# The input projection of a hybrid attention layer: new tokens interleaved with the first prompt tile, constants later, heads rounded one chunk sooner

## The chip, the cores and the metric

The kernel runs on one core of a Trainium2 chip. The metric is the device time of one execution in microseconds; lower is better. A few runs of a kernel agree within about 0.4%.

## The reference, cut to what matters

One layer over a prompt of 1024 rows and 8 new tokens (one for each of 8 sequences with a paged past of 4096 rows). The stage that the change touches computes the projection of all these rows and, for the new tokens, the scores of the second head group against its cached keys:

```python
p = rms_norm(x, g_attn) @ w_in                 # 1024 -> 2840 columns
q = rope(rms_norm(q, g_q), pos)                # 8 heads of 64
k = rope(rms_norm(kv[:, :, :, 0], g_k), pos)   # 3 x 2 heads of 64
nsa_rows, win_rows, sb_rows = ...              # outputs of the layer, and inputs of its attention
z = einsum('bthd,bshd->bhts', q_sb_s, k_cache) * 64 ** -0.5   # 8 sequences x 32 pages x 128 rows
```

Everything behind it (compression of rows, attention, output projection, feed-forward) is the same in both kernels.

## The kernel before, in words

`project` is one block in which five engines run their own instruction lists and meet through semaphores. The rows are cut into nine tiles: tile 0 holds the 8 new tokens, tiles 1 to 8 hold 128 prompt rows each. The 2840 columns are cut into six chunks (`COLS`), the new tokens' q for the cached keys first; the fourth chunk (c = 3) has 280 columns, the others 512. For each tile TensorE turns x (L341), multiplies it with each chunk of `w_in_sb` (L382, eight k-steps into one of four banks of `pp`), ScalarE saves the chunk scaled by the row's 1/rms into `proj_sb` (L303), squares the heads (`qk_squares`, L317 and L319) and takes the root; VectorE does norm and rotation in `rotate` (L411 to L442, ending in `roped`). TensorE turns the heads (`head_transposes`, L361), ScalarE rounds them (`round_turned`, L287), VectorE keeps the rest (`save_turned`, L459), and ScalarE's queue stores both parts (`store_turned`, L278) and the rows (`store_rows`, L266 to L269).

In the same time 256 key pages (256 KB each) stream in: SyncE loads them into six buffers (`key_page`, L189), POOL multiplies each with the new tokens' q (`multiply`, L234, into four product buffers), and VectorE sums each product (`reduce`, L391). The order of these reduces among VectorE's other work is written out by the table `PAGES` (pages of a tile in groups); a `rotate` carries some pages between its steps. SyncE's list holds all loads of the stage in one order: the x tiles (`load`, L178), the weights (L195), the page table, the constants (head norm weights broadcast to all partitions in 14 small transfers, L200 and L203, and the rotation tables, L204 and L205), then the q rows and the pages, which start once the new tokens' q has been stored by ScalarE (`sbq_stored`). The x tile of a later step is loaded between pages. The stage ends when all stores have landed; SyncE's last instructions wait for them, and the next stage begins at L594.

Of the kernel before, what the change touches and what calls it, by code (L numbers as in the profile page):

```python
# [29 lines left out]
NB = 8  # L30
# [74 lines left out]
def project(nc, io, g):  # L105
# [3 lines left out]
    with ExitStack() as ctx:  # L109
# [31 lines left out]
        qb = sb("sb_q_rows", [P, 2, 512])  # L141
        sbq = qb[0:NB, 1, :]
# [13 lines left out]
        multiplied, reduced, rounded = map(sem, ("keys_multiplied", "keys_reduced", "turned_rounded"))  # L156
# [8 lines left out]
        PAGES = [(0, 0, 0, 8)] + [(8, 7, 8, 8)] * TILES  # L165
        FIRST = [[sum(map(sum, PAGES[:n])) + sum(PAGES[n][:k]) for k in range(5)] for n in range(NTILE)]
        pages = lambda n, k: range(FIRST[n][k], FIRST[n][k + 1])

        with nc.Block() as block:
            @block.sync  # L170
            def _(eng):
# [18 lines left out]

                load(0)
                eng.dma_start(gat[:, :], io["g_attn"].rearrange("a (k p) -> p (a k)", p=P), allow_slow_non_contiguous=True).then_inc(gat_loaded, 16)
                wv = io["w_in"][0].rearrange("(k p) n -> p k n", p=P)
                for c, (a, b) in enumerate(COLS):
                    eng.dma_start(w[:, :, a:b], wv[:, :, a:b]).then_inc(w_loaded[c], 16)  # L195
                    if c == 2:
                        load(1)
                eng.dma_start(table[:, :], io["page_table"].rearrange("b (o n) -> o (b n)", o=1)).then_inc(table_loaded, 16)
                for h in range(8):
                    eng.dma_start(gqk[:, h, :], io["g_q"][0].partition_broadcast(P)).then_inc(c_loaded, 16)  # L200
                for r in range(3):
                    for j in range(2):
                        eng.dma_start(gqk[:, 8 + 2 * r + j, :], io["g_k"][0, r].partition_broadcast(P)).then_inc(c_loaded, 16)  # L203
                eng.dma_start(rot[:, 0], io["c_rot"][TILES].rearrange("p (a e) -> p a e", a=2)).then_inc(c_loaded, 16)  # L204
                eng.dma_start(rot[:, 1:NTILE], io["c_rot"][0:TILES].rearrange("n p (a e) -> p n a e", a=2)).then_inc(c_loaded, 16)  # L205
                eng.wait_ge(table_loaded, 16)
                eng.wait_ge(sbq_stored, 16)
                for n in range(NTILE):
                    for m in pages(n, 0):
                        key_page(m)  # L210
                    if n + 2 < NTILE:
                        load(n + 2)
                    for k in (1, 2, 3):
                        for m in pages(n, k):
                            key_page(m)
# [24 lines left out]
            def _(eng):  # L240
# [12 lines left out]
                def store_rows(n):  # L253
# [14 lines left out]
                    eng.wait_ge(proj_saved, 6 * n + 6)  # L268
# [21 lines left out]
                square(0)  # L290
                for n in range(NTILE):
                    R, u = rows(n), n % 2
                    if n + 1 < NTILE:
                        square(n + 1)
                    for c, (a, b) in enumerate(COLS):
                        if n >= 2 and c == 0:
# [3 lines left out]
                        if c == 0:  # L300
                            eng.wait_ge(x_rstd, n + 1)
                        eng.wait_ge(proj_done, 6 * n + c + 1)
                        eng.activation(pj[0:R, u, a:b], pp[0:R, (6 * n + c) % 4, 0:b - a], ACT.Copy, scale=ss[0:R, u, 1:2]).then_inc(proj_saved, 1)  # L303
                        if n == 0 and c == 0:
                            eng.drain()
                            eng.activation(sbq, pj[0:R, u, SBQ0:SBK0], ACT.Copy, scale=SCALE).then_inc(sbq_scaled, 1)
                            eng.wait_ge(sbq_scaled, 1)
                            eng.dma_start(io["sbq_s"], sbq).then_inc(sbq_stored, 16)
                        if n >= 2 and c in (3, 4):
                            round_turned(n - 1, (0, 1) if c == 3 else (2, 3))  # L310
                        if n >= 1 and c == 3:
                            store_rows(n - 1)
# [2060 lines left out]
```

## Time and profile before

| | |
|---|---|
| median of 3 runs (lowest to highest) | 2556.6 us (2553.5 to 2563.56) |
| profiled execution: its time | 2565.99 us |
| profiled execution: its span | 2564.4 us |
| busy, share of the span: PE, DVE, ACT, POOL | 89%, 47%, 31%, 28% |
| projection stage | from the start to about 446 us |
| POOL's page products: first start to last end | 55.5 to 425.0 us |

The page of the profile lists groups of instructions by line, with busy time, mean time, and the idle time before them with what ended it. A view by engine in order of time merges neighbours of one line and gives the start, the length, the count and, in brackets, the idle time before and its releaser. A view by stretch gives each engine's busy time there, the granted clock of TensorE, the mean busy share of the 16 DMA engines and what they moved. PE is TensorE, PEld its weight loads, DVE VectorE, ACT ScalarE, SP SyncE; a q behind the name means a DMA issue on that engine's queue. One fp32 matmul of this stage shows as two records.

### The profile page before, as it was taken

Reading aid. Unit: us, or ns where it says so; the run is one execution under the profiler, and the core shown is the slowest. Engines: PE = TensorE matmul, PEld = TensorE weight load, DVE = VectorE, ACT = ScalarE, POOL = GpSimd, SP = SyncE. Lnnn points to the kernel's source line nnn. Section 1 sums busy time; section 2 is a strip of 40 time slices with the busy share of each in tenths; the row PEclk is TensorE's granted clock in tenths of the full one; section 3 lists DMA queues with packets and bytes.
Section 4 is the critical chain, followed back from the end, with each engine's and each line's share of the span. In section 5 each row is a group of like instructions: output and inputs, shape, how many; then the busy total and the mean of one; then the engine's idle time right before and its main releaser. Section 6 shows DMA issues by size and latency. Waiting matters only on the chain. (4 is left out here: it accounts for less than half of the span.)

```text
span 2564.4 us, 44988 instructions
## 1 busy us (share of the span) xinstructions
PE 2274.3 (89%) x13982; PEld 1856.0 (72%) x13982; DVE 1213.3 (47%) x1851; ACT 798.7 (31%) x1362; POOL 712.9 (28%) x780
## 2 busy tenths in 40 slices
PE   8999994798886768899899889697999999999998
PEld 2444442698883457677766677486999999999998
DVE  1778775233333246566566666663111111145554
ACT  2122221233330035545455555322111111133332
POOL 1998985565523512122122211000000000000000
PEclk9999997599998879878789999898999999999999
DMA  7688886644448463555265523322111111122200
GB/s 261 204 263 266 253 260 207 148 123 115 113 99 245 89 168 105 145 139 138 80 165 145 136 92 99 110 81 91 46 49 45 45 49 45 46 74 75 73 32 26
DMA packets 322185, 317.03 MB, mean 124 GB/s; under 512 B 132354, under 2 KB 230060, under 8 KB 321668
## 3 DMA queue, kind: packets, MB, share of 16 engines
q1 hardware_dynamic: 255124, 240.17, 31.6%
q0 software_dynamic: 18448, 46.72, 7.5%
q10 hardware_dynamic: 48432, 27.93, 3.9%
q8 instruction: 88, 1.44, 0.2%
q14 instruction: 93, 0.76, 0.1%
HBM read 283.00 MB, written 36.44 MB: 125 GB/s over the span
## 5 line engine op out<-in xcount | busy, mean ns | idle before, releaser
L234 POOL TENSOR_TENSOR key_products<-key_pages,sb_q_rows 128x512 f32<-128x512 f32 x256 | 341.0, 1373 | 83.4 <-DMA key_pages<-in_cache_sb_kv 54.9
L382 PE MATMUL pp<-w_in_sb,xT_sb 128*128 128x512 f32 (+3 forms) x864 | 357.8, 575 | 6.3 <-DMA w_in_sb<-in_w_in 6.3
L2084 PE MATMUL pg<-h_turned_hi,w_gu_hi 128*128 128x344 f32 x1056 | 338.2, 320 | 9.9 <-DVE h_turned_lo L2132 9.9
L2086 PE MATMUL pg<-h_turned_hi,w_gu_lo 128*128 128x344 f32 x1056 | 338.1, 320 | 0.0
L2085 PE MATMUL pg<-h_turned_lo,w_gu_hi 128*128 128x344 f32 x1056 | 337.9, 320 | 0.0
L382 PEld LDWEIGHTS pp<-w_in_sb,xT_sb 128*128 128x128 f32 (+1 forms) x864 | 157.5, 184 | 197.4 <-issue 190.2
L2195 POOL DMA_DIRECT2D out_y_prompt<-y_rows x32 | 17.5, 546 | 905.3 <-DVE y_rows L2253 905.3
L1012 POOL TENSOR_SCALAR late<-late 128x128 f32<-128x128 f32 (+3 forms) x64 | 105.3, 1645 | 525.5 <-DVE late L1259 525.4
L2127 DVE TENSOR_TENSOR w_gu_lo<-late,w_gu_hi 128x512 fp32r<-128x512 f32 x88 | 60.9, 692 | 401.9 <-ACT w_gu_hi L2097 401.9
L2213 PE MATMUL py<-w_down_hi,act_hi 128*128 128x256 f32 x704 | 202.6, 288 | 16.6 <-DVE w_down_lo L2270 16.6
L2084 PEld LDWEIGHTS pg<-h_turned_hi,w_gu_hi 128*128 128x128 f32 x1056 | 199.4, 189 | 10.3 <-issue 9.7
L2215 PE MATMUL py<-w_down_hi,act_lo 128*128 128x256 f32 x704 | 202.0, 287 | 0.0
L2214 PE MATMUL py<-w_down_lo,act_hi 128*128 128x256 f32 x704 | 202.0, 287 | 0.0
L2086 PEld LDWEIGHTS pg<-h_turned_hi,w_gu_lo 128*128 128x128 f32 x1056 | 199.4, 189 | 0.0
L543 POOL DMA_DIRECT2D late<-in_cache_nsa_kv x256 | 156.8, 617 | 152.3 <-issue 152.0
L2085 PEld LDWEIGHTS pg<-h_turned_lo,w_gu_hi 128*128 128x128 f32 x1056 | 199.1, 189 | 0.0
L391 DVE TENSOR_REDUCE z_all<-key_products 128x8 f32<-128x512 f32 x256 | 168.5, 681 | 63.5 <-POOL key_products L234 63.4
L2097 ACT ACTIVATE w_gu_hi<-late 128x512 fp32r<-128x512 f32 x88 | 55.7, 633 | 416.1 <-PE pg L2086 410.0
L1255 DVE TENSOR_REDUCE minus_max<-scores 128x1 f32<-128x63 f32 (+4 forms) x192 | 104.1, 542 | 169.8 <-PE scores L1052 150.0
L686 PE MATMUL ph_c<-rows_turned_hi,w_cmp_hi 128*128 128x256 f32 (+1 forms) x544 | 171.0, 314 | 6.2 <-DVE rows_turned_lo L740 6.2
L740 DVE TENSOR_TENSOR rows_turned_lo<-px_c,rows_turned_hi 128x512 fp32r<-128x512 f32 x132 | 90.9, 691 | 173.0 <-ACT rows_turned_hi L800 173.0
L2265 DVE TENSOR_TENSOR act_lo<-swiglu_act,act_hi 128x1408 fp32r<-128x1408 f32 (+1 forms) x72 | 105.9, 1471 | 139.1 <-ACT act_hi L2237 139.1
(297 smaller groups left out, 4757.2 us busy)
## 6 DMA issues: line engine op xcount, KB each, us to landing
key_pages<-in_cache_sb_kv SPq DMA_DIRECT2D x256, 256.0 KB, 3.1
late<-in_cache_sb_kv SPq DMA_DIRECT2D x256, 256.0 KB, 3.0
late<-in_w_gate_up SPq DMA_DIRECT2D x88, 256.0 KB, 2.9
late<-in_cache_nsa_kv POOLq DMA_DIRECT2D x256, 64.0 KB, 2.6
late<-in_cache_nsa_kv SPq DMA_DIRECT2D x256, 64.0 KB, 2.5
late<-in_w_down SPq DMA_DIRECT2D x4, 2816.0 KB, 11.1
w_in_sb<-in_w_in SPq DMA_DIRECT2D x5, 2048.0 KB, 17.3
scratch_T_hi<-turned_hi ACTq DMA_DIRECT2D x8, 896.0 KB
```

The lines of the kernel that those rows point to most:

```text
L234: eng.tensor_tensor(prod[:, m % PR], kr[:, m % KR], qb[:, b % 2], ALU.mult).then_inc(multiplied, 1)
L382: mm = eng.matmul(pp[0:R, m % 4, 0:b - a], xT[:, u, k, 0:R], w[:, k, a:b], start=(k == 0), stop=(k == KT - 1))
L391: eng.tensor_reduce(zd[:, b, :, NPAGE - 1 - p], prod[:, m % PR].rearrange("p (h d) -> p h d", h=NH), AX.X, ALU.add).then_inc(reduced, 1)
L543: eng.dma_start(pg[half:half + 64, h, i // 2, :, r, :], rows).then_inc(rows_loaded[who][h], 16)
L686: eng.matmul(out, w1_hi[:, kk, half, j, :], hi, start=(m == 0), stop=False)
L2084: eng.matmul(pg[:, e, c, 0:CW], w_hi[:, h, j, :], hT_hi[:, k, cols], start=k == 0, stop=False)
L2085: eng.matmul(pg[:, e, c, 0:CW], w_hi[:, h, j, :], hT_lo[:, k, cols], start=False, stop=False)
L2086: mm = eng.matmul(pg[:, e, c, 0:CW], w_lo[:, h, j, :], hT_hi[:, k, cols], start=False, stop=k == KT - 1)
L2213: eng.matmul(out, a_hi[:, h, j, :], wd_hi[:, f, :], start=f == 0, stop=False)
L2214: eng.matmul(out, a_hi[:, h, j, :], wd_lo[:, f, :], start=False, stop=False)
L2215: mm = eng.matmul(out, a_lo[:, h, j, :], wd_hi[:, f, :], start=False, stop=f == NF - 1)
L2265: eng.tensor_tensor(lo, src, hi.bitcast(F32), ALU.subtract).then_inc(a_lo_done, 1)
```

## The change

Tile 0 and tile 1 are interleaved chunk by chunk. For tile 0 the eight k-steps of a chunk go to four column groups (k mod 4), each into its own 32 rows of `pp`; VectorE then adds the four partial results into `proj_sb` (`sum_sample`), and ScalarE scales that in place. `at` gives the new order of the chunks in the banks. The heads are squared, and their root taken, after the fourth chunk of a tile (c = 3) and not after the sixth; the head transposes of the tile before stand at chunks 1 and 2 and not at 4 and 5, and the rounding at chunks 0 and 1. SyncE loads the first three chunks of the weights, then pages, with the last three chunks behind pages 2, 5 and 8, the constants behind page 9, and x tile n behind page 10 or page `FIRST[n - 1][1]`. VectorE's order is written out anew with other `PAGES`; the last six pages are reduced after the last heads. In ScalarE's list `square(n + 1)` stands ahead of the saves of tile n, as before.

```diff
-        PAGES = [(0, 0, 0, 8)] + [(8, 7, 8, 8)] * TILES
+        PAGES = [(4, 6, 5, 5, 3), (0, 0, 0, 8, 5), (4, 0, 0, 8, 6)] + [(6, 5, 8, 8, 6)] * (TILES - 3)
+        PAGES.append((8, 6, 9, 8, NPG - sum(map(sum, PAGES)) - 31))
+        at = lambda n, c: 2 * c + n if n < 2 else 6 * n + c
...
+                load_w(0)
+                load(1)
                 eng.dma_start(table[:, :], io["page_table"].rearrange("b (o n) -> o (b n)", o=1)).then_inc(table_loaded, 16)
+                load_w(1)
+                load_w(2)
                 eng.wait_ge(table_loaded, 16)
                 eng.wait_ge(sbq_stored, 16)
+                for m in range(NPG):
+                    key_page(m)
+                    if m in (2, 5, 8):
+                        load_w(m // 3 + 3)
+                    if m == 9:
+                        load_constants()
+                    for n in range(2, NTILE):
+                        if m == (10 if n == 2 else FIRST[n - 1][1]):
+                            load(n)
...
+                square(0)
+                save(0, 0)
+                square(1)
+                save(1, 0)
+                for c in range(1, 6):
+                    save(0, c)
+                    save(1, c)
+                    if c == 3:
+                        square_heads(0)
+                        root_heads(0)
+                square(2)
+                square_heads(1)
+                store_rows(0)
+                root_heads(1)
+                for n in range(2, NTILE):
+                    if n + 1 < NTILE:
+                        square(n + 1)
+                    for c in range(6):
+                        save(n, c)
+                        if n == 2:
+                            if c == 0:
+                                store_turned(0)
+                            if c in (2, 3):
+                                round_turned(1, (0, 1) if c == 2 else (2, 3))
+                            if c == 4:
+                                store_rows(1)
+                        else:
+                            if c in (0, 1):
+                                round_turned(n - 1, (0, 1) if c == 0 else (2, 3))
+                            if c == 4:
+                                store_rows(n - 1)
+                        if c == 3:
+                            square_heads(n)
+                            root_heads(n)
+                        if c == 5:
+                            store_turned(n - 1)
...
+                    for k in range(KT):
+                        if n == 0:
+                            r0 = 32 * (k % 4)
+                            mm = eng.matmul(pp[r0:r0 + NB, m % 4, 0:b - a], xTs[:, k, :], w[:, k, a:b], start=k < 4, stop=k >= 4)
...
+                for c in range(6):
+                    product(0, c)
+                    if c == 0:
+                        x_transposes(1)
+                    if c == 5:
+                        x_transposes(2)
+                    product(1, c)
+                for n in range(2, NTILE):
+                    for c in range(6):
+                        if n == 2:
+                            if c == 1:
+                                head_transposes(0, range(4))
+                            if c in (3, 4):
+                                head_transposes(1, (0, 1) if c == 3 else (2, 3))
+                        elif c in (1, 2):
+                            head_transposes(n - 1, (0, 1) if c == 1 else (2, 3))
                         if c == 4 and n + 1 < NTILE:
                             x_transposes(n + 1)
...
+                def sum_sample(c):
+                    (a, b), bank = COLS[c], at(0, c) % 4
+                    out = pj[0:NB, 0, a:b]
+                    eng.wait_ge(proj_done, at(0, c) + 1)
+                    eng.tensor_copy(out, pp[0:NB, bank, 0:b - a])
+                    for r in range(1, 4):
+                        eng.drain()
+                        ins = eng.tensor_tensor(out, pp[32 * r:32 * r + NB, bank, 0:b - a], out, ALU.add)
+                    ins.then_inc(summed, 1)
                 save_xT(0)
                 row_rstd(0)
+                sum_sample(0)
+                save_xT(1)
+                row_rstd(1)
+                sum_sample(1)
+                reduce_all(0, 0)
+                sum_sample(2)
+                reduce_all(0, 1)
+                sum_sample(3)
+                reduce_all(0, 2)
+                sum_sample(4)
+                rotate(0)
+                sum_sample(5)
+                save_xT(2)
+                reduce_all(0, 4)
+                save_turned(0, range(4))
+                rotate(1)
+                save_turned(1, (0, 1))
+                reduce_all(1, 4)
+                save_turned(1, (2, 3))
+                reduce_all(2, 0)
+                save_xT(3)
+                rotate(2)
+                reduce_all(2, 4)
+                for n in range(3, NTILE):
+                    reduce_all(n, 0)
+                    save_turned(n - 1, (0, 1))
+                    reduce_all(n, 1)
+                    save_turned(n - 1, (2, 3))
+                    reduce_all(n, 2)
                     if n + 1 < NTILE:
                         save_xT(n + 1)
                     rotate(n)
+                    if n < TILES:
+                        reduce_all(n, 4)
                 save_turned(TILES, range(4))
+                reduce_all(TILES, 4)
```

## Rows read from the trace of the kernel before

**Rows 1.** SyncE in order of time (start us, us, engine, line, operation).
```profile
37.80 5.09 SPq L205 DMA_DIRECT2D rot_sb<-c_rot  x1
...
48.66 0.43 SPq L185 DMA_DIRECT2D sb_q_rows<-scratch_sbq_s  x1
...
50.11 0.35 SPq L189 DMA_DIRECT2D key_pages<-in_cache_sb_kv  x1
...
446.09 0.34 SPq L594 DMA_DIRECT2D pe_rows<-in_pe_cmp_k  x1
```

**Rows 2.** Busy us (x count): length, PE, PEld, DVE, ACT, POOL; clock, DMA share, GB/s.
```profile
350.00:400.00 50.00, 47.30 (x132) 23.76 (x131) 37.53 (x53) 10.27 (x23) 46.22 (x36) 0.97 0.77 248
```

**Rows 3.** TensorE in order of time.
```profile
12.36 26.15 PE L382 MATMUL pp<-w_in_sb,xT_sb 128*8 128x512 f32 x64 [6.31 <-DMA w_in_sb<-in_w_in]
...
135.00 1.44 PE L361 MATMUL pt<-ident,proj_sb 128*128 128x128 f32 x6 [2.67 <-DVE turned_lo L459]
...
2482.85 2.77 PE L2220 MATMUL py<-late,swiglu_act 128*8 128x256 f32 x44
```

**Rows 4.** POOL in order of time.
```profile
55.50 47.12 POOL L234 TENSOR_TENSOR key_products<-key_pages,sb_q_rows 128x512 f32<-128x512 f32 x35 [54.90 <-DMA key_pages<-in_cache_sb_kv]
...
115.48 31.57 POOL L234 TENSOR_TENSOR key_products<-key_pages,sb_q_rows 128x512 f32<-128x512 f32 x25 [1.69 <-DVE z_all L391]
...
421.63 3.34 POOL L234 TENSOR_TENSOR key_products<-key_pages,sb_q_rows 128x512 f32<-128x512 f32 x2 [1.16 <-DVE z_all L391]
```

**Rows 5.** VectorE in order of time.
```profile
101.22 1.09 DVE L411 TENSOR_REDUCE head_ss<-qk_squares 128x14 f32<-128x896 f32 x1 [2.55 <-ACT qk_squares L319]
...
116.02 1.67 DVE L442 TENSOR_TENSOR roped<-rot_a,qk_squares 128x896 f32<-128x896 f32 x1
...
117.62 3.16 DVE L391 TENSOR_REDUCE z_all<-key_products 128x8 f32<-128x512 f32 x5
...
121.32 0.69 DVE L391 TENSOR_REDUCE z_all<-key_products 128x8 f32<-128x512 f32 x1 [0.54 <-POOL key_products L234]
...
161.09 1.68 DVE L442 TENSOR_TENSOR roped<-rot_a,qk_squares 128x896 f32<-128x896 f32 x1
...
428.50 1.09 DVE L442 TENSOR_TENSOR roped<-rot_a,qk_squares 128x896 f32<-128x896 f32 x1
```

**Rows 6.** ScalarE in order of time.
```profile
25.64 0.66 ACT L303 ACTIVATE proj_sb<-pp,ss_sb 8x512 f32<-8x512 f32 x1
...
27.04 0.58 ACTq L308 DMA_DIRECT2D scratch_sbq_s<-sb_q_rows  x1
...
74.20 0.69 ACT L303 ACTIVATE proj_sb<-pp,ss_sb 128x512 f32<-128x512 f32 x1 [6.18 <-PE pp L382]
...
102.99 1.06 ACT L245 ACTIVATE squares_sb<-x_sb 128x1024 f32<-128x1024 f32 x1 [0.34 <-issue]
...
104.21 0.29 ACT L251 ACTIVATE ss_sb<-ss_sb,eps 128x1 f32<-128x1 f32 x1
```

**Rows 7.** Groups by line and shape, first 520 us (x count | busy us, mean ns | idle before).
```profile
L399 DVE TENSOR_TENSOR xT_sb<-px,g_attn_col 128x512 f32<-128x512 f32 x16 | 10.2, 681 | 29.8 <-PE px L341 29.8
```

**Rows 8.** TensorE's weight loads in order of time.
```profile
14.87 0.14 PEld L382 LDWEIGHTS pp<-w_in_sb,xT_sb 128*8 128x8 f32 x1 [0.72 <-issue]
```

**Rows 9.** DMA queues, 30.5 to 31 us (queue, kind: packets, MB, share of 16 engines).
```profile
q10 hardware_dynamic: 16, 0.02, 9.4%
```

**Rows 10.** Busy time in 2 us stretches; the last three columns as in rows 2.
```profile
34.00:36.00 2.00, 2.00 (x9) 0.65 (x8) 0.00 (x0) 0.68 (x1) 0.00 (x0) 1.00 1.05 391
...
40.00:42.00 2.00, 2.00 (x6) 0.36 (x4) 0.42 (x1) 0.00 (x0) 0.00 (x0) 1.00 0.08 20
...
440.00:442.00 2.00, 0.00 (x0) 0.00 (x0) 0.00 (x0) 0.00 (x0) 0.00 (x0) 0.50 1.04 291
```

**Rows 11.** DMA issues of the first 100 us (x count, KB each, median us to landing).
```profile
rot_sb<-c_rot SPq DMA_DIRECT2D x1, 512.0 KB, 15.0
```

**Rows 12.** The x tiles between 60 and 130 us, from issue to landing.
```profile
DMA to landing us min/median/max: 4.3/4.3/4.3
```

More of the change, by code:

```diff
@@ L155, in project @@
         turned, turned_saved, sbq_scaled, sbq_stored = map(sem, ("turned", "turned_saved", "sbq_scaled", "sbq_stored"))
-        multiplied, reduced, rounded = map(sem, ("keys_multiplied", "keys_reduced", "turned_rounded"))
+        multiplied, reduced, rounded, summed = map(sem, ("keys_multiplied", "keys_reduced", "turned_rounded", "sample_summed"))
         PARTS = ([(0, 4, SCALE)], [(0, 2, 1.0), (2, 4, SCALE)], [(0, 2, SCALE), (2, 4, 1.0)], [(0, 2, 1.0)])
@@ L288, in round_turned, with save @@
                         ins.then_inc(rounded, 1)
[L290 to L296, printed above, removed]
+                def save(n, c):
+                    R, u, (a, b) = rows(n), n % 2, COLS[c]
+                    if c == 0:
+                        if n >= 2:
                             eng.wait_ge(sb_stored, 16 * (n - 1))
@@ L362, in head_transposes, with product @@
                         mm.then_inc(turned, 1)
-                for n in range(NTILE):
-                    R, u = rows(n), n % 2
-                    x_transposes(n) if n == 0 else None
-                    for c, (a, b) in enumerate(COLS):
-                        m = 6 * n + c
-                        if c == 0:
-                            eng.wait_ge(x_ready, 2 * n + 2)
+                def product(n, c):
+                    R, u, (a, b), m = rows(n), n % 2, COLS[c], at(n, c)
+                    if c == 0:
+                        eng.wait_ge(x_ready, 2 * n + 2)
+                    if n == 0:
+                        eng.wait_ge(w_loaded[c], 16)
+                    if m >= 4:
+                        eng.wait_ge(proj_saved, m - 3)
+                    for k in range(KT):
+                        if n == 0:
+                            r0 = 32 * (k % 4)
+                            mm = eng.matmul(pp[r0:r0 + NB, m % 4, 0:b - a], xTs[:, k, :], w[:, k, a:b], start=k < 4, stop=k >= 4)
+                        else:
+                            mm = eng.matmul(pp[0:R, m % 4, 0:b - a], xT[:, u, k, 0:R], w[:, k, a:b], start=(k == 0), stop=(k == KT - 1))
+                    mm.then_inc(proj_done, 1)
@@ L381, in _ @@
-                        for k in range(KT):
-                            mm = eng.matmul(pp[0:R, m % 4, 0:b - a], xT[:, u, k, 0:R], w[:, k, a:b], start=(k == 0), stop=(k == KT - 1))
-                        mm.then_inc(proj_done, 1)
+                        product(n, c)
                 head_transposes(TILES, range(4))
@@ L463, in _, with reduce_all @@
                 eng.wait_ge(gat_loaded, 16)
+                def reduce_all(n, k):
+                    for m in pages(n, k):
+                        reduce(m)
+                def sum_sample(c):
[4 more added lines that the diff above has]
+                    for r in range(1, 4):
+                        eng.drain()
+                        ins = eng.tensor_tensor(out, pp[32 * r:32 * r + NB, bank, 0:b - a], out, ALU.add)
+                    ins.then_inc(summed, 1)
@@ L464, in _ @@
                 save_xT(0)
                 row_rstd(0)
-                for n in range(NTILE):
-                    for k in (0, 1):
-                        for m in pages(n, k):
-                            reduce(m)
+                sum_sample(0)
[7 more added lines that the diff above has]
+                reduce_all(0, 2)
@@ L470, in _ @@
                     if n + 1 < NTILE:
                         save_xT(n + 1)
-                    if n >= 1:
-                        save_turned(n - 1, (0, 1))
-                    for m in pages(n, 2):
-                        reduce(m)
-                    if n >= 1:
-                        save_turned(n - 1, (2, 3))
                     rotate(n)
+                    if n < TILES:
+                        reduce_all(n, 4)
                 save_turned(TILES, range(4))
+                reduce_all(TILES, 4)
```

83 lines of the change are left out of this document (36 added, 47 removed).

## The prediction

> **What bounds the kernel now.** Only the projection stage changes; I read that stage and take the rest, from 446.1 us on [rows 1], as it is. I read the engine totals of a steady stretch first, then TensorE, POOL and VectorE in order of time, then ScalarE and the queue of SyncE, and last the landings. In the steady stretch POOL is busy 46.2 of 50 us beside TensorE's 47.3 [rows 2], so their shares do not say which is the bound. The order of time says more. TensorE waits 2.67 us in a tile for VectorE's turned_lo [rows 3], and VectorE gets there only behind the key pages, which come from POOL one in about 1.26 us (25 in 31.57) [rows 4]. The loop goes TensorE, ScalarE, VectorE, POOL, TensorE; it turns in 45.1 us (the end of rotate(1), 117.7, to that of rotate(2), 162.8) [rows 5] and takes 31 pages along. All 256 pages must go through it: POOL begins them at 55.5 and ends at 425.0 [rows 4]. The matmuls of the projection are one lane, the pages are the other, and both are nearly full.
>
> The sum is made against the profiled execution: 2564.4 us span, 2566.0 with what lies around it. That is 9.4 us above the median of the runs, 2556.6; a difference is carried over to the median as it is.
>
> **The matmuls of the new tokens.** A chunk of 512 columns takes 6.87 us (6.18 of waiting and 0.69 of saving) [rows 6], the 280-column one 280/512 of it, 3.8, so tile 0 takes 38.1 us of TensorE. The kernel already runs four column groups of 8 rows in its last stage: 44 records, 22 matmuls of 256 columns, in 2.77 us [rows 3]. At half of 0.86 each they would take 9.4 us one after another, so grouping is worth 3.4 times, and tile 0 falls to about 11.2: 27 us less work on TensorE. In its place each chunk gets four VectorE operations on PSUM (a copy, three adds). The nearest row is 0.68 for 512 columns out of PSUM [rows 7], so 3 us a chunk with the drains, 18 in all, and they stand in VectorE's order ahead of all that follows. The Trainium skill speaks against the change here: "TensorEngine Tiling (Array Packing)", section Performance Considerations, says that packing speeds up TensorE but not the emptying of PSUM, which can then become the limit. Without that rule tile 0 would give 27 us, by it 27 - 18 = 9; both lie inside the range below, and what follows goes by the rows.
>
> **The start.** TensorE begins at 12.36, when the first chunk of w_in is there [rows 3]. Its first weight loads are 0.86 apart (0.14 and 0.72 of waiting) [rows 8], half the pace of a steady chunk (6.87 over 16 records), so product(0,0) ends near 15.9; sum 18.9. ScalarE needs 1.4 from its save to the store of the new tokens' q (25.64 to 27.04) [rows 6]: 20.4. That store, issued at 27.04, moved its packets from 30.5 to 31 [rows 9], so 4.3 to its landing: 24.7. SyncE waits for it, issues the q broadcast, and 1.45 later the first page (48.66 to 50.11) [rows 1]; with some 3 to land, POOL starts at 29, not at 55.5. Product(1,0) waits for save_xT(1), 2 x 0.68: 20.3. TensorE has slack here: six chunks of 2 + 6.9 end near 70, with a wait for x tile 2.
>
> **The page stream.** The queue carries 391 GB/s [rows 10]. w1, w2 and x tile 1, 4.7 MB, land by 24.4. Up to page 9 follow 5.3 MB of weights, ten pages and a q broadcast, 8.2 MB: 21 us, 22.5 with the late issue of the first pages: 47. Then come the constants. Before, the weights ended at 38.1 by the same rate; then the queue moved 20 GB/s [rows 10], and the last constant, issued at 37.8 [rows 1], landed 15.0 later [rows 11], 14.7 us behind the weights. Before, nobody needed the queue then, as POOL had no page yet. Now page 10 stands behind it: 62. Bounds: 0 if pages pass the constants, 15 if not. I take 15, because before the q broadcast was issued only at 48.66 [rows 1], that is, SyncE itself was held. POOL lies idle for 13 us.
>
> **To the end of rotate(1).** VectorE's order is written out: pages 10 to 14, sum 4, rotate(0) with five pages, sum 5, save_xT(2). Pages: 62 to 69.2; sum: 72.2. Rotate(1) takes 16.5 with eight pages (101.22 to 117.7) and a reduce 0.63 (3.16 for five) [rows 5], so rotate(0) takes 14.6: 86.8. Sum 5 and save_xT, 4.4: 91.2. Only then may TensorE start tile 2; it has waited some 20 us. Chunk 0, 6.9 and 1.7 for a slow start as in [rows 8]: 99.8. The transposes of tile 0 and their saves, for which VectorE waits, 2 (estimate from 1.44 for six transposes [rows 3]): 101.8. Rotate(1): 118.3. Before: 117.7. But 31 pages are reduced by then, where it was 8 + 31 = 39.
>
> **The new wait.** ScalarE has square(3) ahead of save(2,0), and square(3) needs x tile 3. SyncE issues that load behind page 40, which waits for product 34, which waits for reduce 30, the last one inside rotate(1). So from 116.6: product 1.4, page and load issued 1.5 (as from 48.66 to 50.11), landing 4.3 [rows 12], square 1.5 (102.99 to 104.50) [rows 6], three saves 2.2, first rounding 0.7 (taken as a save): 128.2. Until then save_turned(1) cannot run; VectorE stands still for 10 us, and so does POOL, four products ahead. TensorE, whose banks wait for these saves, stops at the fifth chunk. In later tiles the load is issued five pages ahead of VectorE's need; I find 2 us of wait for VectorE, which POOL's four buffers hide (price if not: 2 a tile, 10 in all).
>
> From 128.2: save 1.4; four waiting reduces 2.5; page 35 at 133; save 1.1; four pages 5; save_xT 1.4; rotate(2) 17: it ends at 157, less the overlap of POOL's run ahead, some 1.5: 155.5, with 48 pages reduced.
>
> **The steady tiles.** Now 33 pages go with a tile. TensorE needs 38.1 and 22 transposes at 0.24: 43.4 at most. Heads rounded a chunk sooner take the waits between VectorE and TensorE out of the loop, so POOL alone sets the pace. It made 35 pages in 47.12 with one rotate among them and no wait [rows 4]; 33 would be 47.12 - 2 x 1.23 = 44.7, and the slower 1.26 beside save_turned adds 0.8: 45.5. Upper bound, if the old loop stays: 45.1 + 2 x 1.23 = 47.5; lower 44.7. Five periods, and one with 37 pages (50.5), are 278 us; rotate(8) ends at 433.5. Before: 429.6 [rows 5].
>
> **The tail.** Before, 16.5 us lie between rotate(8) and the next stage [rows 1, 5], filled by transposes and the stores of the turned heads. That stays, and z's 1.05 MB, so far written earlier, goes beside these stores, as six pages are reduced last: at 291 GB/s [rows 10] 3.6, less 1.3 in which the queue had room: 2.3. The stage ends at 452.3, not 446.1.
>
> Sum: +6 us: 2572 for a profiled execution, **2563** on the median.
>
> **The rivals.** (1) The constants don't hold the pages. For it: at 20 GB/s most of the queue was free. Against: SyncE was held too. Page 10 then comes at 48 and rotate(1) ends some 11 sooner (the sums then wait for TensorE): 2552. (2) Faster: TensorE's 27 us get through, because POOL is not the limit in the steady tiles and the lost pages are caught up; it decides if a page costs under 1.15 us there. For it: spans on POOL are rough. Against: VectorE waits 0.54 for POOL before a reduce [rows 5]. Time: 2556.6 - 27, about 2530. (3) Slower: the wait for the x tile bites in each tile, because rotate leaves POOL fewer than two products in hand, and the period stays at 47.5. Price 5 x 2 for the wait and 6 x 2 for the period: +28, down to +17 with part of it: about 2580. (4) The change doesn't do what it says: the column groups don't overlap. Tile 0 stays at 38, TensorE ends tiles 0 and 1 near 97, tile 2 starts some 7 later: 2570. The 2.77 us speak against it.
>
> **How the numbers follow.** My sum 0.53, rival 1 0.17, rival 2 0.12, rival 3 0.15, rival 4 0.03. 0.5% is 12.8 us, about what a measurement of this kernel can tell from no change. Faster: rival 2 and a little of rival 1, 0.14. Slower: rival 3 and the upper end of my sum, 0.21. Same: 0.65. Range: the sum with its period between 44.7 and 47.5 (-5, +12) and rival 1 (-11) give 2552 to 2575; I take 2545 to 2579, to rival 3 above, and below for both gains together.
>
> **What would show it.** Right: POOL's first product near 29, and a gap of some 13 us after page 9; TensorE idle for some 20 us before tile 2; VectorE and POOL still for 10 us after rotate(1) while ScalarE waits for an x tile; periods of 45 to 46 with 33 pages. Wrong: pages that land between the constants, a tile 2 that starts before 80, periods under 44.

## The result and the profile after

| | before | after |
|---|---|---|
| median (lowest to highest) | 2555.1 us (2553.1 to 2563.6) | 2587.9 us (2573.3 to 2589.7) |
| ratio after/before, 95% interval | | 1.011 [1.007, 1.015] |
| profiled execution: span | 2564.4 us | 2585.0 us |
| first load of the next stage | 446.1 us | 477.0 us |

The change makes the kernel slower by 33 us on the median. The forecast was 2563, with 2579 as its upper end. The projection stage alone ends 30.9 us later; the two profiled spans differ by 20.6. Most of the difference lies in the attention behind it, from SyncE's load of tri to that of g_out, which took 697 us in the one execution and 689 in the other. The 19 to 25 runs of the kernel before that go with each batch of experiments lie between 2545 and 2584 us, wider apart than the 0.4% of a few runs. So the stage's end is the finer measure, and I use it below; between kernels the time follows it to about 9 us.

POOL's products after the change, in order of time; in brackets how long POOL stood before the row, and for whom:

```profile
28.13 1.26 POOL L245 TENSOR_TENSOR key_products<-key_pages,sb_q_rows 128x512 f32<-128x512 f32 x1 [27.53 <-DMA key_pages<-in_cache_sb_kv]
...
36.51 3.72 POOL L245 TENSOR_TENSOR key_products<-key_pages,sb_q_rows 128x512 f32<-128x512 f32 x3 [4.37 <-DVE z_all L455]
...
51.77 1.26 POOL L245 TENSOR_TENSOR key_products<-key_pages,sb_q_rows 128x512 f32<-128x512 f32 x1 [3.57 <-DMA key_pages<-in_cache_sb_kv]
70.70 1.26 POOL L245 TENSOR_TENSOR key_products<-key_pages,sb_q_rows 128x512 f32<-128x512 f32 x1 [17.67 <-DMA key_pages<-in_cache_sb_kv]
...
99.67 3.72 POOL L245 TENSOR_TENSOR key_products<-key_pages,sb_q_rows 128x512 f32<-128x512 f32 x3 [7.15 <-DVE z_all L455]
112.49 2.94 POOL L245 TENSOR_TENSOR key_products<-key_pages,sb_q_rows 128x512 f32<-128x512 f32 x2 [9.10 <-DVE z_all L455]
...
139.32 20.91 POOL L245 TENSOR_TENSOR key_products<-key_pages,sb_q_rows 128x512 f32<-128x512 f32 x15 [11.08 <-DVE z_all L455]
...
200.03 6.64 POOL L245 TENSOR_TENSOR key_products<-key_pages,sb_q_rows 128x512 f32<-128x512 f32 x4 [1.16 <-DVE z_all L455]
208.36 8.25 POOL L245 TENSOR_TENSOR key_products<-key_pages,sb_q_rows 128x512 f32<-128x512 f32 x6 [1.69 <-DVE z_all L455]
```

POOL starts 27 us sooner than in [rows 4], and then stands: 4.4 us for page 3, 17.7 for page 10, and 7.2, 9.1 and 11.1 for VectorE, whose list stands at sum 5 and save_xT(2), at tile 0's transposes and at tile 1's rounded heads. The first of these rows names VectorE, but the fourth product needs no reduce, as there are four product buffers: page 3, issued at 29.24 behind a chunk of the weights, landed 7.2 us later. In e5 and s1 the same wait is put down to the page. From 28 to 164 us it makes 52 products in 136 us; before, it made 74 in the 108 us from 55 to 163. That is what rotate(2) shows, the first point that lies at nearly the same time in both kernels (164.1, before 162.8): by its end 48 pages are reduced, before it was 70. At before's pace of 1.43 us a page (186 pages in 266.8 us from there to rotate(8)) 22 pages are 31.5 us, and six of them, 8.6, are pushed into the tail. The steady tiles run at 1.455 a page (202 in 293.9), so the slope is nearly the old one: **by this account the loss is a debt of pages from the first three tiles, paid later at the old pace.** 1.3 + 16 x 1.434 + 202 x 0.021 + 2.5 of tail come to the 30.9 us of the stage. An account is not a cause: e2 below makes the steady tiles 10.5 us shorter.

SyncE's queue at the constants, then stretches of time (busy us and count of PE, PEld, DVE, ACT, POOL; granted clock, DMA share, GB/s):

```profile
42.31 5.77 SPq L204 DMA_DIRECT2D g_qk_sb<-in_g_q  x8
48.12 3.25 SPq L207 DMA_DIRECT2D g_qk_sb<-in_g_k  x6
...
54.74 10.56 SPq L193 DMA_DIRECT2D key_pages<-in_cache_sb_kv  x1
65.41 1.50 SPq L182 DMA_DIRECT2D x_sb<-in_x_prompt  x1
```

```profile
24.00:36.00 12.00, 12.00 (x38) 4.69 (x37) 3.44 (x6) 1.36 (x2) 3.77 (x3) 0.91 0.73 232
44.00:46.00 2.00, 2.00 (x6) 0.84 (x5) 1.60 (x4) 0.72 (x1) 1.52 (x2) 1.00 1.05 389
52.00:54.00 2.00, 2.00 (x14) 0.91 (x16) 0.90 (x2) 0.00 (x0) 1.03 (x1) 1.00 0.07 18
60.00:62.00 2.00, 2.00 (x6) 0.61 (x4) 0.00 (x0) 0.00 (x0) 0.00 (x0) 1.00 0.10 24
99.00:102.00 3.00, 3.00 (x4) 1.45 (x5) 1.71 (x3) 2.84 (x7) 2.33 (x2) 0.50 0.00 0
102.00:105.00 3.00, 3.00 (x5) 1.12 (x5) 0.00 (x0) 0.58 (x2) 1.39 (x2) 0.54 0.58 179
105.00:108.00 3.00, 3.00 (x9) 1.33 (x8) 0.00 (x0) 0.00 (x0) 0.00 (x0) 1.00 0.54 190
```

The 14 small broadcasts and the two rotation tables sit behind page 9. The first stretch is the start of the pages, at 232 GB/s. At 45 us the queue carries 389; from 52 to 62 it carries 18 to 28 in stretches of 2 us (the first and the last are shown), at a DMA share of 0.07 to 0.12, and SyncE is held for 10.56 us at page 10. The last three lines belong to TensorE's first chunk of tile 2, below.

TensorE's chunks, and VectorE's sum of the first of them:

```profile
12.43 3.60 PE L423 MATMUL pp<-w_in_sb,x_sample_turned 128*8 128x512 f32 x16 [6.42 <-DMA w_in_sb<-in_w_in]
...
30.36 1.90 PE L423 MATMUL pp<-w_in_sb,x_sample_turned 128*8 128x512 f32 x16
...
73.73 8.87 PE L425 MATMUL pp<-w_in_sb,xT_sb 128*128 128x512 f32 x16
98.98 9.98 PE L425 MATMUL pp<-w_in_sb,xT_sb 128*128 128x512 f32 x16 [16.38 <-ACT proj_sb L315]
```

```profile
16.09 0.68 DVE L537 COPY proj_sb<-pp 8x512 f32<-8x512 f32 x1 [6.81 <-PE pp L423]
16.85 2.21 DVE L540 TENSOR_TENSOR proj_sb<-pp,proj_sb 8x512 f32<-8x512 f32 x3
```

ScalarE's square of the next x tile, and VectorE at rotate(1) and rotate(2):

```profile
133.26 1.06 ACT L256 ACTIVATE squares_sb<-x_sb 128x1024 f32<-128x1024 f32 x1 [21.53 <-DMA x_sb<-in_x_prompt]
...
175.06 1.06 ACT L256 ACTIVATE squares_sb<-x_sb 128x1024 f32<-128x1024 f32 x1 [18.76 <-DMA x_sb<-in_x_prompt]
...
223.34 1.06 ACT L256 ACTIVATE squares_sb<-x_sb 128x1024 f32<-128x1024 f32 x1 [15.64 <-DMA x_sb<-in_x_prompt]
```

```profile
125.44 1.67 DVE L507 TENSOR_TENSOR roped<-rot_a,qk_squares 128x896 f32<-128x896 f32 x1
137.23 1.35 DVE L524 SCALAR_TENSOR_TENSOR turned_lo<-pt,turned_hi 128x512 fp32r<-128x512 f32 x3 [10.12 <-ACT turned_hi L298]
...
162.47 1.67 DVE L507 TENSOR_TENSOR roped<-rot_a,qk_squares 128x896 f32<-128x896 f32 x1
```

```profile
456.32 1.67 DVE L507 TENSOR_TENSOR roped<-rot_a,qk_squares 128x896 f32<-128x896 f32 x1
```

```profile
477.00 0.34 SPq L695 DMA_DIRECT2D pe_rows<-in_pe_cmp_k  x1
```

TensorE's 16.38 us before tile 2 are put down to ScalarE's save; by the kernel it waits for VectorE's save_xT(2), which ended at the same moment. ScalarE stands before its square of each x tile from tile 3 on, since that tile is not there, and VectorE stands 10.1 us after rotate(1) for turned_hi, which ScalarE can only make behind that square.

### The profile page after: what moved, and what is told of

The parts are those of the page before. It is cut to its first block and busy times, and to the rows that moved or that the text cites. A ratio compares the mean times of both kernels' runs of the same rounds, so it can differ in the third digit from the quotient of the medians.

```text
span 2585.0 us, 45030 instructions
## 1 busy us (share of the span) xinstructions
PE 2254.8 (87%) x13982; PEld 1852.0 (72%) x13982; DVE 1231.8 (48%) x1875; ACT 797.6 (31%) x1362; POOL 712.3 (28%) x780
## 5 line engine op out<-in xcount | busy, mean ns | idle before, releaser
L425 PE MATMUL pp<-w_in_sb,xT_sb 128*128 128x512 f32 (+1 forms) x768 | 327.1, 585 | 19.7 <-ACT proj_sb L315 16.4
L425 PEld LDWEIGHTS pp<-w_in_sb,xT_sb 128*128 128x128 f32 x768 | 151.3, 200 | 183.0 <-issue 156.5
```

The lines of the kernel that those rows point to most:

```text
L425: mm = eng.matmul(pp[0:R, m % 4, 0:b - a], xT[:, u, k, 0:R], w[:, k, a:b], start=(k == 0), stop=(k == KT - 1))
```

## The experiments

All are cut from the kernel after, but for b1. Ends of the rotations are start plus length of VectorE's row "roped"; the period is the mean from rotate(2) to rotate(7); all times are microseconds. Each ratio is to runs of the kernel before in the same batch.

| kernel | page 10 | rotate(1) | rotate(2) | rotate(8) | period | stage end | median, ratio to before |
|---|---|---|---|---|---|---|---|
| before | | 117.7 | 162.8 | 429.6 | 45.1 (31 pages) | 446.1 | 2555 to 2562, 1 |
| after | 70.7 | 127.1 | 164.1 | 458.0 | 48.2 (33 pages) | 477.0 | 2587.9, 1.011 [1.007, 1.015] |
| e3_const_pool | 71.6 | 128.4 | 165.7 | 459.1 | 48.1 | 478.2 | 2590.3, 1.011 [1.003, 1.019] |
| s1_small_const | 55.0 | 112.3 | 150.3 | 445.7 | 48.5 | 464.7 | 2581.7, 1.010 [1.008, 1.013] |
| e1_square_later | 70.1 | 125.2 | 154.3 | 442.5 | 47.4 | 461.6 | 2568.7, 1.003 [1.000, 1.007] |
| e2_x_early | 70.0 | 125.1 | 154.1 | 437.5 | 46.4 | 456.5 | 2574.1, 1.004 [1.001, 1.008] |
| e5_no_groups | 71.2 | 120.8 | 158.0 | 452.2 | 48.2 | 471.2 | 2585.6, 1.010 [1.006, 1.013] |
| b1_groups_only | | 122.8 | 168.0 | 432.2 | 44.6 (31 pages) | 448.7 | 2560.9, 1.001 [0.999, 1.003] |
| r1_round_later | 71.1 | 127.1 | 156.3 | 439.9 | 46.4 | 458.9 | 2579.9, one run |
| h1_half_pool | 70.0 | 117.7 | 141.1 | 401.9 | 43.2 | 427.6 | 2545.4, one run |
| s2_combined | 54.9 | 101.5 | 130.6 | 419.6 | 47.4 | 438.6 | 2553.2, 0.997 [0.995, 1.000] |
| s3_pr6 | 56.1 | 102.8 | 131.0 | 420.1 | 47.4 | 439.1 | 2545.0, 0.994 [0.991, 0.997] |
| s4_rot11 | 55.6 | 102.2 | 131.3 | 413.8 | 46.0 | 433.0 | 2541.0, 0.993 [0.991, 0.996] |

**What holds page 10: the queue or the transfers?** e3 issues the constants from POOL at the start:

```diff
-                    if m == 9:
-                        load_constants()
...
+                # gpsimd, ahead of its first multiply
+                for h in range(8):
+                    eng.dma_start(gqk[:, h, :], io["g_q"][0].partition_broadcast(P)).then_inc(c_loaded, 16)
```

> The changed kernel with the 16 constant transfers issued from POOL's queue at the start instead of from SyncE's queue behind page 9. Theory A (the constants hold the page stream on their queue): no gap of 17 us after page 9, page 10 multiplied near 53 and not 70.7; VectorE then waits for TensorE's fourth and fifth chunks (near 55 and 64), tile 2 starts some 14 us sooner (near 85), time 2570 to 2576. Theory B (the hole comes from the weights and x tile 2 in the stream, not from the constants): page 10 still after 65, time 2588.

Measured: 2590.3, page 10 at 71.6, as after, but for another reason: the first product moves from 28.1 to 49.7, and behind page 9 POOL now stands 3.3 us and not 17.7. So theory B's time came out and its reason did not: without the constants there is no such hole behind page 9. POOL's first product and page 10, and two stretches while the constants are under way:

```profile
49.73 3.72 POOL L234 TENSOR_TENSOR key_products<-key_pages,sb_q_rows 128x512 f32<-128x512 f32 x3 [36.90 <-DMA key_pages<-in_cache_sb_kv]
...
71.55 12.49 POOL L234 TENSOR_TENSOR key_products<-key_pages,sb_q_rows 128x512 f32<-128x512 f32 x10 [3.25 <-DMA key_pages<-in_cache_sb_kv]
```

```profile
10.00:20.00 10.00, 0.00 (x0) 0.00 (x0) 0.00 (x0) 0.00 (x0) 2.83 (x5) 1.00 0.98 82
20.00:30.00 10.00, 0.00 (x0) 0.00 (x0) 0.00 (x0) 0.00 (x0) 0.00 (x0) 1.00 0.97 159
```

The DMA engines are busy to 0.97 and carry 82 and 159 GB/s: the first weights now wait beside the constants. Taking them from SyncE's queue and sending them first does not help; the price goes with the transfers to where they stand. (The trace shows POOL's transfers as another kind, software_dynamic, so the two prices are not the same measurement.) The Trainium skill has this as a rule: "DMA: Bandwidth & Descriptors", section Issuing engines are not separate DMA queues, says that transfers of all issuing engines end on the same 16 DMA engines, so that a second issuer saves only issue time. The run agrees, by the 21.6 us.

s1 keeps the place and sends fewer: each of the four different rows of 64 factors once, spread over the heads by VectorE's operand.

```diff
-                    for h in range(8):
-                        eng.dma_start(gqk[:, h, :], io["g_q"][0].partition_broadcast(P)).then_inc(c_loaded, 16)
+                    eng.dma_start(gqk[:, 0, :], io["g_q"][0].partition_broadcast(P)).then_inc(c_loaded, 16)
...
-                    eng.tensor_tensor(r1[0:R], r1[0:R], gqk[0:R], ALU.mult)
+                    eng.tensor_tensor(r1[0:R, 0:8, :], r1[0:R, 0:8, :], gqk[0:R, 0, :].unsqueeze(1).broadcast_to([R, 8, HD]), ALU.mult)
```

> The changed kernel with 4 transfers for the head-norm constants (32 KB each in the program's view, one head's 64 columns broadcast over the partitions, spread over the heads by VectorE when it uses them) instead of 14. Theory (the 14 transfers hold page 10 back, 17.7 us of idle POOL ahead of it): the hole behind page 9 is about 7 us, page 10's product at about 60 instead of 70.7, rotate(1) ends about 8 to 10 us sooner than 127.1, the stage ends at about 468 instead of 477.0, and the time is about 2578. Rival (the hole is the x tile's 1 MB and the pages' own pace, not the 14 transfers): page 10 stays at about 70, time about 2588.

POOL at pages 9 and 10, and the queue in its stretches:

```profile
51.25 1.26 POOL L243 TENSOR_TENSOR key_products<-key_pages,sb_q_rows 128x512 f32<-128x512 f32 x1 [3.58 <-DMA key_pages<-in_cache_sb_kv]
55.01 1.27 POOL L243 TENSOR_TENSOR key_products<-key_pages,sb_q_rows 128x512 f32<-128x512 f32 x1 [2.50 <-DMA key_pages<-in_cache_sb_kv]
```

```profile
48.00:50.00 2.00, 2.00 (x9) 1.63 (x10) 0.39 (x1) 0.00 (x0) 0.00 (x0) 1.00 0.93 303
52.00:54.00 2.00, 2.00 (x17) 0.52 (x10) 1.35 (x3) 0.00 (x0) 0.51 (x1) 1.00 1.05 354
```

The gap shrinks from 17.7 to 2.5, the queue stays at 291 to 354 GB/s from 48 to 54, and rotate(1) ends 14.8 sooner, more than expected. So the hole was the ten further broadcasts; whether by their number or by their 0.3 MB, s1 doesn't separate. Of the 14.8, 12.3 are left at the end of the stage; in the ratio hardly any of it shows (1.010 against 1.011). 12.3 us are 0.5%, and the two intervals leave room for that, so the ratios neither show the gain nor speak against it.

**The x tile.** e1 puts the square behind the rounding, e2 loads the tile sooner:

```diff
-                    if n + 1 < NTILE:
-                        square(n + 1)
                     for c in range(6):
...
                         if c == 3:
+                            if n + 1 < NTILE:
+                                square(n + 1)
                             square_heads(n)
```

> The changed kernel with one move in ScalarE's list: square(n + 1) stands behind the rounding of tile n - 1 and not ahead of the saves of tile n. Theory A (ScalarE's wait for the x tile is a hole of 9 us after rotate(1) and sets the period of the later tiles): the hole goes, periods fall from 48 to about 45.5, the stage ends 20 to 26 us sooner (477 to about 453), time about 2564. Theory B (the periods of 48 are what 33 pages beside one rotate cost on POOL and VectorE, whatever ScalarE waits for): only the hole goes, periods stay at 47 to 48, the stage ends near 468, time about 2579.

```diff
-                        if m == (10 if n == 2 else FIRST[n - 1][1]):
+                        if m == (10 if n == 2 else FIRST[n - 1][1] - 12):
                             load(n)
```

> The changed kernel with the loads of x tiles 3 to 8 issued 12 pages sooner, ScalarE's list as changed. Theory A: the same gain as with square moved, since it is the late landing of the x tile that ScalarE waits for: stage end near 453, time about 2564. Theory B: stage end near 468, time about 2579. A third reading, that it is the order in ScalarE's list and not the landing (square itself, 1.5 us, delays the saves): no gain, 2588.

ScalarE's waits for x tiles in the kernel after, 165 to 455 us (us in all, times, longest):

```profile
ACT squares_sb L256 <- DMA x_sb<-in_x_prompt: 83.4, 5, 18.8
```

In e2 this row is gone. Both take 8 us out between rotate(1) and rotate(2), and the period falls from 48.2 to 47.4 in e1 and 46.4 in e2: 15.5 us by rotate(8) in e1, 20.5 in e2. e2's stage end, 456.5, is near theory A's 453; e1's, 461.6, lies between the two theories, with theory B's period. In the time both come back to within 0.4% of before. The late x tile is the largest single cost of the change.

From rotate(2) to rotate(8), waits in the kernel after (us in all, times, longest):

```profile
POOL key_products L245 <- DVE z_all L455: 20.7, 15, 1.8
POOL key_products L245 <- DMA key_pages<-in_cache_sb_kv: 5.4, 8, 1.6
...
DVE turned_lo L524 <- ACT turned_hi L298: 16.2, 5, 4.1
```

and POOL's only row in e2:

```profile
POOL key_products L245 <- DVE z_all L455: 19.0, 11, 1.8
```

VectorE stands 21.5 us in five tiles in the kernel after (these 16.2, and 5.3 for px), but POOL stands for VectorE hardly longer than in e2. What POOL has more of is waits for transfers, 5.4 for pages and 1.6 for q rows, and e2 has none of them. In e1, which leaves the load in its place among the pages, 1.0 of the page waits is left. Why the pages land late in the kernel after is not shown by these runs.

**The column groups.** e5 takes them out of the change, b1 puts them alone into the kernel before:

```diff
-                            mm = eng.matmul(pp[r0:r0 + NB, m % 4, 0:b - a], xTs[:, k, :], w[:, k, a:b], start=k < 4, stop=k >= 4)
+                            mm = eng.matmul(pp[0:NB, m % 4, 0:b - a], xTs[:, k, :], w[:, k, a:b], start=(k == 0), stop=(k == KT - 1))
```

> The changed kernel with tile 0 multiplied in one column group, eight steps one after another, and a single copy in place of copy and three adds; all else as changed. Theory A (TensorE's lead is not used: it waits 16 us before tile 2 and 5 to 7 us in each later tile): TensorE has 27 us more to do in tile 0, tile 2 starts up to 8 us later, VectorE has 13 us less, time 2584 to 2596. Rival (the column groups carry the stage): 27 us more, 2615.

```diff
# on the kernel before
+                            if n == 0:
+                                r0 = 32 * (k % 4)
+                                mm = eng.matmul(pp[r0:r0 + NB, m % 4, 0:b - a], xTs[:, k, :], w[:, k, a:b], start=k < 4, stop=k >= 4)
```

> The kernel before with one part of the change alone: tile 0's product of the new tokens in four column groups, its sums on VectorE; constants and rounding stay where they were. Theory (the pages set the pace of the first two tiles, the 27 us of TensorE are covered): stage end within 5 us of 446, the time the same as before. Rival (TensorE's chain up to rotate(1) counts): 13 to 27 us faster.

b1 is as fast as before (1.001), and without the groups e5 ends its stage even 5.8 sooner than after: 28 us of TensorE (five chunks from 7.03 to 1.90, one from 3.94 to 1.13), with the sums that they need, are worth nothing in either kernel. In b1 the sums do not eat the gain: the last ends at 45.5, before the first product at 59.2, and TensorE then waits 9.1 us for rotate(0). In the kernel after, VectorE's sums, 2.9 us a chunk, are paid where POOL waits for VectorE: without the adds the wait of 7.2 at sum 5 is 4.6. And e5's TensorE starts tile 2 after 0.62 us of idling instead of 16.38; its first chunk takes 7.13 and not 9.98, and the wait of 9.1 behind it is 6.2:

```profile
95.50 4.99 PE L424 MATMUL pp<-w_in_sb,xT_sb 128*128 128x512 f32 x11 [0.62 <-DVE xT_sb L463]
```

**The rounding.** r1 undoes the third part on e2, where no x tile disturbs it:

```diff
-                            if c in (0, 1):
-                                round_turned(n - 1, (0, 1) if c == 0 else (2, 3))
+                            if c in (1, 2):
+                                round_turned(n - 1, (0, 1) if c == 1 else (2, 3))
```

> The kernel with x tiles sooner (period 46.6), but the heads of a tile turned and rounded one chunk later in the steady tiles, which undoes the third part of the change. Theory (POOL's lane is the bound, TensorE's wait for turned_lo is not on it): the period stays within 0.4 of 46.6. Rival (the rounding sooner is what shortened it): 47.5 or more, and TensorE's waits for turned_lo grow.

The period stays at 46.4. TensorE's wait for turned_lo, 200 to 350 us, in e2 and in r1:

```profile
PE pt L409 <- DVE turned_lo L524: 11.4, 3, 4.3
```

```profile
PE pt L409 <- DVE turned_lo L524: 12.1, 3, 4.4
```

It is there either way, 3.8 to 4 us in a tile, and the period does not follow where the heads are turned.

**What sets the steady period.** h1 lets POOL multiply half of each page, on e2; the other half of each product buffer is set to zero once, so half of z is left out:

```diff
-                    eng.tensor_tensor(prod[:, m % PR], kr[:, m % KR], qb[:, b % 2], ALU.mult).then_inc(multiplied, 1)
+                    eng.tensor_tensor(prod[:, m % PR, 0:256], kr[:, m % KR, 0:256], qb[:, b % 2, 0:256], ALU.mult).then_inc(multiplied, 1)
```

> The kernel with x tiles 3 to 8 issued 12 pages sooner, and POOL multiplying only 256 of the 512 columns of each page; the other half of z is zero, so half of that product is left out. If POOL's chain of pages is what sets the 46.6 us of a steady tile: the period falls to about 43, TensorE's own busy time in a tile. If it is TensorE with its waits for turned_lo: it stays at 46 to 47.

The period falls to 43.2. From 250 to 300 us, e2 and then h1:

```profile
250.00:300.00 50.00, 46.00 (x126) 22.93 (x125) 39.22 (x54) 10.89 (x24) 46.55 (x37) 0.93 0.84 262
```

```profile
250.00:300.00 50.00, 48.18 (x146) 24.87 (x146) 38.59 (x59) 11.70 (x26) 29.94 (x39) 1.00 0.87 278
```

POOL goes from 46.55 to 29.94 of 50 us, TensorE from 46.0 to 48.18. POOL's lane is the bound at 46.4, and the next limit lies 3 us below. A shorter product also lets VectorE's operations through sooner (s3 below), so the lane is the products together with the operations that they exclude.

s2 joins s1 and e2 and spreads VectorE's sums:

```diff
                 sum_sample(3)
-                reduce_all(0, 2)
                 sum_sample(4)
-                rotate(0)
+                reduce_all(0, 2)
                 sum_sample(5)
                 save_xT(2)
+                rotate(0)
```

> The changed kernel with the constants in 4 small transfers, the x tiles 3 to 8 issued 12 pages sooner, and VectorE's column-group sums spread between pages 10 and 14 and ahead of the first rotation. If the two causes found so far (the constants' 14 transfers behind page 9, the x tile's wait ahead of ScalarE's square in each tile) are separate and add up: stage end 20.5 (x early) plus 8 to 10 (constants) plus 3 to 6 (order of the sums) sooner than 477.0, so 440 to 448, and the time 2545 to 2560. Rival (they share one limit, the pages' transfers in the first tiles): stage end about 455, time about 2574 as with x early alone.

The gains add: 38.4 us sooner at rotate(8) than after (20.5 and 12.3 by the single runs; the 5.6 left over I put down to the order of the sums, which no run tests alone), and a little faster than before (0.997 [0.995, 1.000]). Its period is 47.4, 1 us above e2's; the likely reason is that the factors are now multiplied in two VectorE operations (1.27 and 1.62 us for 1.67), behind which POOL stands once more (1.16 in each rotation). s3 gives it six product buffers, s4 eleven pages inside a rotation:

```diff
-        KR, PR, NPG = 6, 4, NB * NPAGE
+        KR, PR, NPG = 6, 6, NB * NPAGE
```

> The combined kernel (x tiles sooner, 4 small constant transfers, VectorE's sums reordered; steady period 47.4) with six buffers for POOL's products instead of four. Theory A (POOL stands in each rotation because its four buffers are full): the idle 1.76, 1.16 and 1.69 us of a rotation vanish, the period falls to 43 to 44, the time by 15 to 20 us. Theory B (VectorE's operations with two operands in SBUF and POOL's products hold each other up: the 128x512 product of the projection with the head factors takes 3.55 us, the 128x384 one behind it 0.55, and the first ends about 0.5 after POOL's run of products ends): POOL's run before it is two products longer, that operation takes about 6.0 instead of 3.55, and the period stays at 46.5 to 47.4.

```diff
-        PAGES = [(4, 6, 5, 5, 3), (0, 0, 0, 8, 5), (4, 0, 0, 8, 6)] + [(6, 5, 8, 8, 6)] * (TILES - 3)
+        PAGES = [(4, 6, 5, 5, 3), (0, 0, 0, 8, 5), (4, 0, 0, 8, 6)] + [(5, 4, 7, 11, 6)] * (TILES - 3)
...
+                    cut = [0, 2, 4, 6, 6, 8] if len(own) < 11 else [0, 2, 5, 7, 9, 11]
```

> The combined kernel with 11 pages instead of 8 reduced inside each rotation of the steady tiles (and three fewer outside it), one of them between the products with cos and sin. Theory A (POOL waits for free buffers, as a rotation frees only 8): the idle time of POOL in a rotation falls from 4.6 to about 1, the period from 47.4 to 44. Theory B (the operations themselves exclude each other): the idle becomes longer products, the period falls by less than 1.5.

VectorE's two products with the head factors and POOL's runs around them, s2 (four buffers):

```profile
303.94 3.54 DVE L484 TENSOR_TENSOR normed<-proj_sb,head_ss 128x512 f32<-128x512 f32 x1
307.40 0.55 DVE L485 TENSOR_TENSOR normed<-proj_sb,head_ss 128x384 f32<-128x384 f32 x1
```

```profile
270.47 36.46 POOL L243 TENSOR_TENSOR key_products<-key_pages,sb_q_rows 128x512 f32<-128x512 f32 x29 [1.69 <-DVE z_all L453]
308.69 2.94 POOL L243 TENSOR_TENSOR key_products<-key_pages,sb_q_rows 128x512 f32<-128x512 f32 x2 [1.76 <-DVE z_all L453]
```

and s3 (six):

```profile
301.96 5.99 DVE L484 TENSOR_TENSOR normed<-proj_sb,head_ss 128x512 f32<-128x512 f32 x1
307.87 0.55 DVE L485 TENSOR_TENSOR normed<-proj_sb,head_ss 128x384 f32<-128x384 f32 x1
```

```profile
270.93 36.47 POOL L243 TENSOR_TENSOR key_products<-key_pages,sb_q_rows 128x512 f32<-128x512 f32 x29 [1.69 <-DVE z_all L453]
309.15 2.94 POOL L243 TENSOR_TENSOR key_products<-key_pages,sb_q_rows 128x512 f32<-128x512 f32 x2 [1.76 <-DVE z_all L453]
```

POOL's run ends at 306.93 in s2 and at 307.40 in s3; the first VectorE operation ends 0.55 behind it in both, and 0.55 is also what the smaller one takes while POOL stands. It began 2.99 and 5.44 us before POOL's end: two more buffers, two more products of 1.23. So the operation waits until POOL runs out of free buffers, and theory A falls: six buffers leave the period at 47.4 and the idle rows (1.76, 1.16, 1.69) as they were. The Trainium skill explains it in "SBUF — State Buffer", section Who interferes with whom: a VectorE operation with two operands in SBUF and a GpSimd operation that reads SBUF share a read interface, and whoever comes first holds it for its whole instruction. The runs agree, and show more: VectorE waits out not one instruction of POOL but the rest of its run.

s4 gains 1.4 in the period, as theory B had it, and 5.6 at the end of the stage. It is the fastest kernel here, 0.993 of before; s3 comes to 0.994 with a stage no shorter than s2's, so a difference of this size in the time is not told apart from s2's by these runs. The gain of s4's period is seen in its trace.

## Why the prediction was wrong, step by step

Right, with what was measured:
- The start: product(0,0) ended at 16.0 (forecast 15.9), a grouped chunk took 1.90, its sum 0.68 + 2.21 (forecast 3), POOL began at 28.1 (29).
- Constants hold pages (rival 1 fell), by 17.7 us of idle POOL; it is the many small broadcasts that hold them (s1), which I didn't see.
- TensorE idle before tile 2, 16.4 us (some 20); VectorE's hole after rotate(1), 10.1 (10). From rotate(1) to rotate(2) it took 37.0 (37.2).
- The tail: 19.0 (18.8). Rivals 2 and 4 fell: POOL is the limit, and the groups overlap.

Wrong, and the two parts make up the 24.7 us of the stage (477.0 against 452.3):

**The page stream up to page 10, 8.8 us.** Page 9 was multiplied at 51.8, not 47, and page 10 at 70.7, not 62. The mechanism held; two sizes were off. "The queue carries 391 GB/s" did not hold at the start of the pages: from 24 to 36 it carried 232. At 391 the difference is 4.9 us, where I had 1.5 for the late issue; that is most of the delay of page 9. And I let the constants cost 15 us from one landing [rows 11]; from page 9 to page 10 it took 18.9. Rotate(0) and rotate(1) then ended 7.8 and 8.8 later than forecast. Within this, tile 2 began with 16.4 us of idling behind TensorE: its granted clock was 0.50 from 99 to 102, the 1.2 GHz level, and 0.54 in the mean to 105, and the chunk took 9.98, where I had 8.6.

**The steady tiles, 15.9 us** (293.9 against 278). Two steps failed here.
- "2 us of wait for VectorE, which POOL's four buffers hide". The 2 us stood there without a working. VectorE waited twice that, 4.3 a tile (1.9 to 4.1 for turned_hi, 0.7 to 1.5 for px). The buffers did hide most of it from POOL, which stood for VectorE only 1.7 us longer than in e2; but POOL also stood 7.0 us for late pages and q rows, a wait that the sum did not have. With the x tiles sooner both go, and the tiles from rotate(2) to rotate(8) take 10.5 less (e2: 283.4). Rival 3 had nearly this price, 10, with a chance of 0.15; its reason, too few products in hand at POOL, is not what the trace shows.
- "Heads rounded a chunk sooner take the waits between VectorE and TensorE out of the loop, so POOL alone sets the pace", at 45.5. POOL does set it (h1), but its pace is 46.4, and that makes the other 5.4. I read it from the 35 products in 47.12 us with one rotation among them [rows 4]. That rotation was rotate(0), at whose start POOL had all four product buffers free, and POOL did not stand once in it. In rotate(2) of the same trace it stands three times (1.06, 1.16, 1.69), and in e2 mostly twice (1.76, 1.69). Beyond 1.23 a page a rotation cost POOL 4.1 us in rotate(0), and 5.8 in e2. The full period of [rows 5] warned of it: 45.1 - 31 x 1.23 = 7.0. Without the late x tile the pace lies between my 45.5 and my upper bound of 47.5; with it the period came out 0.7 above that bound.

What the sum lacked was an account. I had 31 pages by rotate(1) against 39, and 48 by rotate(2), and let a shorter period make them good; set beside the 70 that before has by then, at before's own pace, they give a stage some 18 us longer and not 6 (16 pages 22.9, less the 7.3 that my rotate(2) ended sooner, plus 2.3 of tail). The other 13 are the 8.8 above and 4.2 by which the steady tiles are slower than before's pace.

## What to carry to other kernels

When two lanes are full, count the work that each has done at the same point of time in both versions; an earlier start is worth only what is left of it at the first point where the old order comes back. Time taken from a lane that is not the last to finish is worth nothing, even 28 us of it, and what the edit moves (16 constants, one x load) is what counts. Take the price of a repeated step from a later turn, not from the first, which starts with empty buffers.

## What the runs showed of the hardware

- With fourteen broadcasts of 32 KB and 0.6 MB of tables the transfers ran at 18 to 28 GB/s for 10 us, and SyncE was held for 10.56 us at page 10; with four broadcasts in place of the fourteen the rate was 291 to 354 (s1, 48 to 54 us). A DMA share of 0.07 to 0.12 of 16 engines is as much as one or two would do; which ones, and why, no run here shows.
- A VectorE operation on 512 columns with both operands in SBUF needed 0.55 us once POOL stood; from its start it took 3.54 while POOL had four buffers to fill and 5.99 with six (s2, s3).
- TensorE's granted clock was 0.50 behind 16.4 us of idling and 1.00 six us later; without the idling it was 1.00 from 98 to 107, in tile 2's first chunks (e5_no_groups).
